# Hybrid retention and S5 block on eight cores: the key and value weights of head 0 trade places in the ring, and the rotary tables are issued ahead of one regrouping

## The edit

In the ring, the value weights of head 0 now take the place that its key weights had (slot 0, behind the query weights), and the key weights the place that the value weights had (slot 4, loaded early, in block 6). The load list keeps its other entries, so part 2 of `ap` 8, whose slot is 0, now replaces the value weights. SP issues the four tables ahead of `u_across(6)` and no longer behind it, with cosq and sinq first, and waits for the first two units of ("u", 7) only.

```diff
--- before.py
+++ after.py
@@ -134,7 +134,7 @@
 def middle_blocks():
     b = []
     for cc in range(8):
-        b += [(("wq", "wk")[cc - 6], 0)] if cc >= 6 else []
+        b += [(("wq", "wv")[cc - 6], 0)] if cc >= 6 else []
         b += aps(cc)
     return b
 
@@ -143,7 +143,7 @@
     b = []
     for h in range(4):
         b += [("wq", h), ("wk", h)] if h else []
-        b += [("wv", h)] + aps(8 + 2 * h) + [("wg", h)] + aps(9 + 2 * h)
+        b += [("wv" if h else "wk", h)] + aps(8 + 2 * h) + [("wg", h)] + aps(9 + 2 * h)
     return b + back_blocks()
 
 
@@ -540,16 +540,16 @@
     xp_from(0); xp_from(1)
     u_across(0)
     for cc in range(1, 8):
+        if cc == 6:
+            for g in range(2):
+                full_wait(e, t, s, ("u", 7, g))
+            e.dma_start(out=t.cosq[:], in_=d.cosq[0]).then_inc(s.d_q, 16)
+            e.dma_start(out=t.sinq[:], in_=d.sinq[0]).then_inc(s.d_q, 16)
+            for x, y in ((t.cosk, d.cosk), (t.sink, d.sink)):
+                e.dma_start(out=x[:], in_=y[:]).then_inc(s.d_kt, 16)
         u_across(cc)
         if cc < 7:
             xp_from(cc + 1)
-        if cc == 6:
-            for g in range(4):
-                full_wait(e, t, s, ("u", 7, g))
-            for x, y in ((t.cosk, d.cosk), (t.sink, d.sink)):
-                e.dma_start(out=x[:], in_=y[:]).then_inc(s.d_kt, 16)
-            e.dma_start(out=t.cosq[:], in_=d.cosq[0]).then_inc(s.d_q, 16)
-            e.dma_start(out=t.sinq[:], in_=d.sinq[0]).then_inc(s.d_q, 16)
     for h in range(1, 4):
         freed_wait(e, s, ("q", h - 1, 0, 1))
         freed_wait(e, s, ("q", h - 1, 1, 1))
@@ -673,13 +673,13 @@
     for block in pending + [("wu", 2)]:
         pool_load(e, d, t, s, block)
     pending = middle_blocks()[3:] + late_blocks() + [("dn", 1, ft) for ft in range(NBOTH, 16)]
-    pending.remove(("wv", 0))
+    pending.remove(("wk", 0))
     for cc in range(8):
         wsum(cc, 0); wsum(cc, 1)
         if cc < 5:
             pool_load(e, d, t, s, ("wu", cc + 3))
         if cc == 6:
-            pool_load(e, d, t, s, ("wv", 0))
+            pool_load(e, d, t, s, ("wk", 0))
         fin(cc, 0); fin(cc, 1)
         while released(pending[0]) <= PLACE[("ap", cc)]:
             pool_load(e, d, t, s, pending.pop(0))
```

## The program it belongs to

```python
def block(x, c):   # sh1, sc1, g1, sh2, sc2, g2 = split(silu(c) @ w_ada + b_ada)
    h = rms_norm(x, norm1_w) * (1.0 + sc1) + sh1
    q, k, v, g, u = jnp.split(h @ w_in, [1024, 2048, 3072, 4096], axis=-1)
    q = rotary(q.reshape(b, l, 4, 256), pos); k = rotary(k.reshape(b, l, 4, 256), pos)
    ret = head_group_norm(retention(q, k, v), ret_norm_w)
    ret_out = silu(g) * ret
    ssm = s5_scan(u, a_re, a_im, log_step, b_re, b_im, c_re, c_im, d)   # 64 groups of 16 channels
    ssm_g = gelu(ssm)
    ssm_out = ssm_g * sigmoid(ssm_g @ w_glu + b_glu)
    x = x + g1 * (concat([ret_out, ssm_out]) @ w_out)
    h = rms_norm(x, norm2_w) * (1.0 + sc2) + sh2
    gate, up = jnp.split(h @ w_gate_up, 2, axis=-1)
    x = x + g2 * ((silu(gate) * up) @ w_down)
    return rms_norm(x, final_norm_w)

def rotary(x, pos):      # cos, sin of pos * 10000 ** (-i / 128)
    x1, x2 = x[..., :128], x[..., 128:]
    return concat([x1 * cos - x2 * sin, x2 * cos + x1 * sin])
```

## The kernel as it stood

| what | value |
|---|---|
| time before, median of 3 runs | 1894.08 us (1893.04 to 2107.45) |
| profiled execution: its own time, and its span | 1893.94 us, 1892.9 us (core 5) |
| PE busy, share of the span | 1677.1 us, 89% |
| DVE, ACT, POOL busy | 35%, 24%, 17% |
| granted PE clock, all cores | 0.955 to 0.958 |
| tables issued by SP at | cosk 484.96, sink 485.35, cosq 487.07, sinq 487.67 us |
| their landing after issue | cosk 15.0, sink 22.6, cosq 25.4, sinq 27.3 us |
| cosq and sinq of a later head, fastest landing | 4.2 and 6.1 us |
| regrouping of block 6: landing of one copy, median | 3.0 us |
| regrouping of block 7: issued 490.64 to 512.82, landing of one copy, median | 20.0 us |
| POOL issues value weights of head 0 (slot 4) | 499.24 us |
| POOL issues key weights of head 0 (slot 0), then both parts of `ap` 7 | 527.74 us, 528.31 us |
| POOL issues `ap` 8 part 2 (slot 0), gate weights (slot 1), `ap` 9 part 1 | 564.24, 564.81, 565.33 us |
| 1 MB weight load, issue to landing, median: w_in, w_gu | 16.5 us, 9.5 us |

### Profiler output for the unedited kernel

The page is one execution under the profiler, slowest core; times in us unless marked ns, Lnnn a source line. Parts: engine busy times, 40 slices in busy tenths (PEclk is TensorE's granted clock), DMA queues, the critical chain, the costliest instruction groups (busy, mean ns, idle before and its releaser), DMA issues.

```text
span 1892.9 us, 26670 instructions; the slowest of 8 cores (1884.1 to 1892.9 us)
## 1 busy us (share of the span) xinstructions
PE 1677.1 (89%) x10088; PEld 917.0 (48%) x10088; DVE 669.1 (35%) x1138; ACT 456.7 (24%) x751; POOL 316.4 (17%) x402
## 2 busy tenths in 40 slices
PE   0227789988769999999999999999999999999997
PEld 0006675444337767754444444444444444444476
DVE  1384465799862143153541111111111101111254
ACT  1223355466512212241430000000000000001232
POOL 1455111333342232220000000000000000001010
PEclk9758899999889999999999999999999999999998
DMA  9999563577769788599955343424454344435622
GB/s 206 233 173 191 120 137 56 100 130 131 142 116 167 144 144 145 90 224 194 172 88 100 67 89 67 75 47 76 77 105 88 68 79 77 73 63 92 107 89 91
DMA packets 50972, 219.50 MB, mean 116 GB/s; under 512 B 6560, under 2 KB 20896, under 8 KB 31264
## 3 DMA queue, kind: packets, MB, share of 16 engines
q0 software_dynamic: 25344, 167.78, 52.8%
q1 hardware_dynamic: 25504, 50.02, 8.5%
HBM read 370.87 MB, written 10.49 MB: 201 GB/s over the span
## 4 chain that ended last, share of the span: by engine, by line
PE 77%; DMA 11%; DVE 8%; issue 2%; POOL 1%; ACT 1%; SPq 0%; DVEq 0%; ACTq 0%; POOLq 0%
PE psum L977 32%; PE psum L987 16%; PE psum L888 6%; PE psum L968 5%; PE psum L879 5%; PE psum L804 5%; DMA ring<-w_ada 2%; DMA xb<-xT 2%; PE psum L822 2%; DMA ring<-w_out 2%; DMA ring<-w_in 2%; DMA sinq_sb<-sinq 1%; DVE acc L1315 1%; DMA xp<-po 1%; DVE w L1479 1%
## 5 line engine op out<-in xcount | busy, mean ns | idle before, releaser
L977 PE MATMUL psum<-h,ring 128*128 128x512 bf16 x2816 | 608.4, 379 | 0.0
L977 PEld LDWEIGHTS psum<-h,ring 128*128 128x128 bf16 x2816 | 275.6, 98 | 332.3 <-issue 0.6
L1715 DVE TENSOR_TENSOR act<-psum,sgb 128x512 bf16<-128x512 f32 x88 | 60.8, 691 | 530.1 <-PE psum L977 529.2
L1261 ACT ACTIVATE sgb<-psum 128x512 bf16<-128x512 f32 x88 | 52.4, 597 | 688.0 <-PE psum L977 688.0
L987 PE MATMUL psum<-act,ring 128*128 128x512 bf16 x836 | 180.8, 379 | 2.1 <-DVE act L1715 2.1
L1646 DVE SCALAR_TENSOR_TENSOR x<-psum,g,x 128x512 f32<-128x512 f32 (+1 forms) x109 | 74.8, 686 | 287.6 <-PE psum L987 220.1
L879 PE MATMUL psum<-h,ring 128*128 128x512 bf16 x512 | 115.5, 388 | 21.6 <-DMA ring<-w_in 12.5
L987 PEld LDWEIGHTS psum<-act,ring 128*128 128x128 bf16 x836 | 81.6, 98 | 101.2 <-issue 3.0
L987 PE MATMUL psum<-act,kept 128*128 128x256 bf16 (+1 forms) x858 | 125.0, 308 | 0.0
L804 PE MATMUL psum<-ring,h 128*128 128x256 bf16 x1024 | 118.8, 280 | 6.2 <-DMA ring<-w_in 6.2
L822 PE MATMUL psum<-h,ring 128*128 128x512 bf16 x512 | 114.5, 383 | 0.0
(11 more groups left out here) (226 smaller groups left out, 1654.3 us busy)
## 6 DMA issues: line engine op xcount, KB each, us to landing
ring<-w_ada POOLq DMA_DIRECT2D x48, 1024.0 KB, 17.0
ring<-w_gu POOLq DMA_DIRECT2D x44, 1024.0 KB, 9.5
ring<-w_in POOLq DMA_DIRECT2D x24, 1024.0 KB, 16.5
xb<-xT SPq DMA_DIRECT2D x16, 1024.0 KB, 29.1
ring<-w_out POOLq DMA_DIRECT2D x16, 1024.0 KB, 21.4
ring<-w_dn POOLq DMA_DIRECT2D x19, 704.0 KB, 7.2
kept<-w_dn POOLq DMA_DIRECT2D x13, 704.0 KB, 23.0
x<-xmT SPq DMA_DIRECT2D x4, 2048.0 KB, 28.9
```

What stands on the lines that cost most here:

```text
L977: ins = e.matmul(p, w[:, int(kind == "up"), kc, :], t.h2[:, kc, tok(g)], start=(kc == 0), stop=(kc == 15))
L1261: e.activation(t.sgb[k % 2][:], p, AF.Silu).then_inc(free_of(s, gates[k]), 1)
L1715: e.tensor_tensor(t.act[:, f % 22, tok(g)], p, t.sgb[k % 2][:], op=ALU.mult).then_inc(free_of(s, ("up", f, g)), 1)
```

## On the chip

Change in run time: +1.4%.

| | before | changed |
|---|---|---|
| time, median | 1894.41 us | 1920.26 us |
| ratio, with its 95% interval | | 1.0138 [1.0113, 1.0163] |
| span of core 5 in the profiled execution | 1892.9 us | 1916.2 us |
| span of the slowest core in it | 1892.9 us (core 5) | 1924.6 us (core 3) |
| another chip, kernel before beside it: median, ratio | 1896.71 us | 1921.35 us, 1.0128 [1.0112, 1.0144] |

Medians are over all executions, while the ratio leaves out the one slow execution, 2107.45 us of the kernel before.

A forecast was written before the change was run, and what follows sets the result against it. The prediction took PE to be bound by waits from 450 to 600 us. It summed 1894 + 4 (late regrouping, net) + 12 (late gate units) = 1910 us, with 1899 to 1919 us in 8 of 10.

The forecast's parts named there:

- The gate units' delay: Ahead of the gate units: part 2 of `ap` 8 waits for the value units' end, gate weights behind it; cost 12 us.
- The clock after a wait: PE's units right behind waits: the prediction had no term for a slower clock and called later PE work back to back.
- Early key weights: Key units: the 12.46 us wait goes, but PE then waits for `ap` 7 instead; gain 0 to 1 us.
- The regrouping of block 6: At block 6: landing at 494 to 499 us, wanted at 487.84; cost about 9 us, 5.14 us of DVE back, net +4.
- The way to a faster kernel, 1889 us: Regrouping slips in before 488 us; early key units bring `ap` 7 and later loads sooner, hiding the gate weights' delay.
- the sum of 16 us: Whole kernel: 4 us for the late regrouping and 12 us for the gate units, added to 1894 us.

## Looking back

### Why the prediction was wrong

The forecast was 1910 us with a range of 1899 to 1919; the time was 1920.26 us. The direction was right, and so was the mechanism of the larger part, the slots. The sum was 10 us short: it had no term for the slow clock behind the waits that the change moves (5.1 us), and it took the late regrouping at +4 where it cost 6, for a wrong reason. Times within the kernel are of core 5.

**Main cause of the slowdown.** It is the slot that part 2 of `ap` 8 now has to wait for. Putting the value weights of head 0 into slot 0 makes that load wait for the last value unit (issued at 587.29 us, not at 564.24), with the gate weights behind it in POOL's in-order list. The exchange of slots alone cost 17.5 us (1.0091 of the kernel before), and the changed kernel with slots 0 and 4 exchanged for the later blocks, so that part 2 of `ap` 9 and no longer part 2 of `ap` 8 waits for the value units, took 16.1 us less (1905.25 for 1921.35 us). The tables' new place alone cost 6.0 us (1.0034). Their sum, 1.25%, is close to the 1.28 and 1.38% measured for both on two chips.

**The gate units' delay, forecast 12 us from loads that wait for the last value unit.** Right: from the value units to the gate units core 5 lost 12.7 us, in waits of 6.31 us for `ap` 8 and 5.68 us for the gate weights, the latter landing 16.2 us after issue. With the gate weights issued ahead of that part of `ap` 8, only the second wait vanished and the kernel came to 1.0093 in place of 1.0128.

**The clock after a wait, left out of the sum.** This is the term that failed by most. In the kernel before the clock was low behind the 12.46 us wait for the key weights (0.54 from 540 to 545 us), and the slow units there (9.27 us for 32 matmuls that take 7.07) only filled time until `ap` 7 landed, for which PE still waited 1.74 us. In the changed kernel the idle time comes directly in front of units whose delay nothing hides: 9.36 us for 7.08 after `ap` 7, and 16.61 us for 14.15 in the gate units, at a granted clock of 0.50 (1.2 GHz) where it had been 1.00. Of the delay on core 5, steps of 2.7 and 2.4 us stand there. The exchange of slots alone shows the gap too: 17.5 us, where 12 us at most were forecast for it. With both waits ahead of the gate units gone, those units took 14.15 us again.

**Early key weights, forecast to gain 0 to 1 us, as the wait only moves on to `ap` 7.** The wait did move: 12.46 us for the key weights and 1.74 us for part 2 of `ap` 7 became 10.34 and 5.33 us in front of the two parts of `ap` 7, whose loads POOL issues behind the last query unit as before. But it was no gain: 0.8 us were lost by `ap` 7, and 2.7 us more, those of the clock above, by the start of the value units.

**The regrouping of block 6, forecast to be 9 us late, with 5 us back from the tables, net +4.** The sizes were wrong and so was part of the reason. PE waited 14.36 us and not 9, and 8.2 us came back and not 5, since a wait of 3.09 us at `bd` went and the one ahead of the last query unit fell from 9.19 to 4.18 us; net 6.1 us at the last query unit, 6.0 us in the kernel with the tables moved alone. Beside the later issue, I had put the delay down to the queue behind 2 MB of tables. But the tables landed 5.5 to 10.4 us after issue, all by 486.2 us, as the DMA engines were nearly idle when they went out (a share of 0.13 from 474 to 478 us). What hurt is that the sixteen copies were issued 10 us later and so ran into the two weight loads of `ap` 6, 1 MB each. Issue of these loads, and landing of the copies issued before 484 us and after (POOL and tile uR, core 5 of the changed kernel):

```profile
483.81 1.10 POOL L591 DMA_DIRECT2D ring<-w_ada  x2
...
L527 SPq DMA_DIRECT2D uR<-uM x10: 585/593/950, 477.8 to 483.9; - x10
...
DMA to landing us min/median/max: 3.9/5.4/8.9
...
L527 SPq DMA_DIRECT2D uR<-uM x6: 586/594/2009, 484.5 to 489.1; - x6
...
DMA to landing us min/median/max: 11.7/12.8/14.9
```

With the two loads held back until the copies had landed, and the tables still in front, no copy of core 5 took over 6.6 us (7.7 on any core), the wait fell to 4.28 us and the kernel took 12.6 us less (1908.79 for 1921.35 us). With the copies issued ahead of the tables, but still beside the loads, the wait stayed at 9.9 to 14.6 us on seven of eight cores. The Trainium skill, "DMA: Bandwidth & Descriptors", section "Queues, rings and completion order", says that each DMA engine takes turns between the queues it has work for, a packet at a time; the same page's section "Issuing engines are not separate DMA queues" says that transfers of all issuing engines share the same 16. The landing times agree that the transfers share their engines: 32 KB copies of SP took 1.9 us with little beside them and up to 16.7 us beside POOL's 2 MB. The taking of turns itself no run here shows.

**The way to a faster kernel, 1889 us.** It needed the regrouping to land before 488 us and the loads behind the key units to come sooner. Neither happened: the last copy landed at 502 us, and POOL issued part 2 of `ap` 8 at 587.29, not earlier but 23 us later.

**The rest.** Against the sum of 16 us core 5 lost 2.1 us more by the regrouping, 0.8 by `ap` 7, 0.7 ahead of the gate units and 5.1 by the clock, and won 1.4 back behind them: 23.3 us. The other cores at the usual clock lost 12.9 to 24.3 us, so core 5 stands for the slowest ones. The medians differ by 25.9 us. Two of four executions had two cores at a lower clock (0.81 over 23 us in the one with a trace), and these took 1922 and 1926 us against 1918 us without it; that puts the median some 2 us higher. What brings it on stays open, and no experiment was aimed at it.

### What to carry to other kernels

In a ring with an in-order load list, swapping two blocks swaps what their successors wait for: go through the next user of each slot, its release and every load behind it, before counting the gain of the block that comes early. When a small copy is moved in time, look at which large loads it now runs beside, not only at what stands in front of it in its own queue. And when a wait on PE moves, charge the slow clock behind it to the units that follow it now.

### What was unexpected of the hardware

- Copies of 32 KB landed in 1.9 us each (median of twelve) with little beside them, in 3.9 to 8.9 us behind 2 MB of tables, and in 9.9 to 16.7 us when issued after two 1 MB weight loads of another engine. Whether the last copy went out 0.1 us ahead of these loads or 1.4 us behind them made PE wait 4.14 us on one core and 14.55 us on another of the same execution.
- Four tables of 512 KB landed within 10.4 us of issue with the DMA engines otherwise nearly free, where the same four had taken up to 27.3 us beside weight loads. The wait for sinq in the kernel before was set by what ran beside it.
- Two of the four cores of a die were granted a mean clock of 0.81 over 23 us of one execution of the changed kernel while the other two had 0.99 and 1.00; a second execution had the same two cores at the same lower mean over the whole span, two had none.
